# Gate matrices as one float32 product of two VectorE-built operands, and an earlier copy and addition in each expert tile's turn

**Profile.** One profiled execution on the slowest core, in us unless ns is written; L12 is line 12 of the kernel. 1 busy time (PEld: TensorE's weight loads), 2 busy tenths in 40 slices (PEclk: granted clock), 3 DMA queues, 4 the chain that ended last, 5 costly groups with the idle time before them and its releaser, 6 DMA issues.

```text
span 2668.0 us, 37571 instructions
## 1 busy us (share of the span) xinstructions
PE 2379.7 (89%) x14455; PEld 2001.3 (75%) x14455; DVE 1605.1 (60%) x1803; ACT 1057.6 (40%) x1276; POOL 410.4 (15%) x179
## 2 busy tenths in 40 slices
PE   6489999488757959999898989999999999999997
PEld 2189999355545959888777878788888888888885
DVE  0277766533417757767888688645555555555555
ACT  1156687111103333454454544444433333333333
POOL 0000000265411000000444455600000000000000
PEclk9799999799967989999999999999999999999998
DMA  9544543388745734456566698685666666666662
GB/s 379 246 156 174 180 167 142 118 323 302 282 170 221 252 127 170 158 195 213 162 219 211 220 335 290 240 287 180 228 250 232 232 235 235 233 233 233 233 233 109
DMA packets 135238, 587.11 MB, mean 220 GB/s; under 512 B 11708, under 2 KB 61252, under 8 KB 75368
## 3 DMA queue, kind: packets, MB, share of 16 engines
q1 hardware_dynamic: 124928, 530.43, 55.6%
q0 software_dynamic: 10224, 55.51, 5.8%
HBM read 540.08 MB, written 45.80 MB: 220 GB/s over the span
## 4 chain that ended last, share of the span: by engine, by line
PE 78%; DMA 6%; DVE 6%; issue 5%; ACT 3%; POOL 2%; SPq 1%; DVEq 0%; ACTq 0%; POOLq 0%
PE ps L519 75%; DVE sb L1367 4%; DMA sb<-in_w_ada 3%; PE ps L554 2%; ACT sb L1075 1%; POOL sb L2099 1%; DMA sb<-in_peer_v,sb 1%; DMA a_dram<-sb 1%; DVE sb L1373 1%; DVE sb L1370 1%; DMA sb<-rows_dram 0%; SPq L443 0%; PE ps L522 0%; POOL sb L2194 0%; PE ps L908 0%
## 5 line engine op out<-in xcount | busy, mean ns | idle before, releaser
L519 PE MATMUL ps<-sb,sb 128*128 128x512 f32 (+7 forms) x13386 | 2235.1, 328 | 200.5 <-DVE sb L1367 124.0
L519 PEld LDWEIGHTS ps<-sb,sb 128*128 128x128 f32 (+1 forms) x13386 | 1956.7, 187 | 523.7 <-issue 176.8
L1367 DVE TENSOR_TENSOR sb<-sb,sb 128x2048 fp32r<-128x2048 f32 (+13 forms) x652 | 1182.3, 1834 | 625.5 <-ACT sb L1075 599.9
L1075 ACT CAST sb<-sb 128x2048 fp32r<-128x2048 f32 x340 | 647.8, 1906 | 939.6 <-PE ps L519 939.2
L2099 POOL TENSOR_TENSOR sb<-sb,sb 128x1024 f32<-128x1024 f32 (+3 forms) x93 | 320.5, 3456 | 580.9 <-DVE sb L1367 510.2
L554 PE MATMUL ps<-sb,sb 128*32 128x512 f32 x768 | 117.9, 709 | 32.8 <-DMA sb<-in_w_ada 21.8
L1367 DVE TENSOR_TENSOR sb<-sb,ps 128x256 f32<-128x256 f32 (+3 forms) x193 | 92.9, 486 | 87.6 <-PE ps L519 81.7
L1367 DVE TENSOR_TENSOR sb<-ps,sb 128x256 f32<-128x256 f32 (+7 forms) x54 | 18.8, 378 | 160.1 <-PE ps L519 154.5
L1373 DVE SCALAR_TENSOR_TENSOR sb<-sb,sb,sb 128x288 f32<-128x288 f32 (+3 forms) x192 | 86.8, 475 | 22.0 <-DMA sb<-v_dram 4.5
L554 PEld LDWEIGHTS ps<-sb,sb 128*32 128x32 f32 x768 | 18.5, 119 | 81.3 <-DMA sb<-in_w_ada 50.8
L1279 ACT COPY sb<-ps 128x512 f32<-128x512 f32 x64 | 66.6, 1155 | 22.8 <-DMA g_dram<-sb 22.8
(11 more groups left out here) (163 smaller groups left out, 604.1 us busy)
## 6 DMA issues: line engine op xcount, KB each, us to landing
sb<-in_peer_u SPq DMA_DIRECT2D x128, 1024.0 KB, 5.1
sb<-in_peer_v SPq DMA_DIRECT2D x128, 1024.0 KB, 5.2
sb<-in_w_ada SPq DMA_DIRECT2D x96, 1024.0 KB, 7.8
sb<-in_w_in SPq DMA_DIRECT2D x52, 1024.0 KB, 4.7
sb<-in_w_out SPq DMA_DIRECT2D x16, 1024.0 KB, 4.9
sb<-in_w_q SPq DMA_DIRECT2D x16, 1024.0 KB, 4.8
a_dram<-sb SPq DMA_DIRECT2D x128, 128.0 KB, 5.1
g_dram<-sb SPq DMA_DIRECT2D x8, 2048.0 KB, 12.2
```

What stands on the lines that cost most here:

```text
L519: return pe.matmul(out, l, r, start=start, stop=stop)
L1075: act.copy(whi[:, slot % 2], wring[:, slot]).then_inc(sem("hi_ready"), 1)
L1367: return dve.tensor_tensor(out, x, y, op)
```

**Starting point.**

| what | before |
|---|---|
| time, median of 3 | 2675.65 us |
| profiled execution, its own time | 2669.56 us |
| its span | 2668.0 us |
| granted TensorE clock, mean over the span | 0.947 of full speed |
| TensorE matmul busy | 2379.7 us, 89% |
| VectorE busy | 1605.1 us, 60% |
| ScalarE busy | 1057.6 us, 40% |
| GpSimd busy | 410.4 us, 15% |

**Task.**

```python
eid = i1 * PEER_NKEYS + i2
gate = jax.nn.softmax(cv, axis=-1)
a = jnp.einsum('td,thkd->thk', xb, u_tab[eid])
coef = (gate * jax.nn.gelu(a.astype(jnp.float32), approximate=False)).astype(xb.dtype)
return jnp.einsum('thk,thkd->td', coef, v_tab[eid])
```

**Modification.** VectorE writes both operands in float32: the first one-hot by one comparison over 8 tokens, and the second with the gate multiplied in, by one `tensor_scalar` (compare, then multiply, both with a column of scalars) for each token. TensorE makes one float32 product per token in place of three bfloat16 ones. The split of the gate in three parts (`gate_parts`) and the multiplication on GpSimd (`gate_rows`) are gone; GpSimd keeps the gathers for the sample tokens. Apart from that, ScalarE's `half` goes ahead of its cast, and VectorE's `add_halves` ahead of the retrieval piece and of `low`, in each u tile's turn.

```diff
-        Aoh = take_b(2, GT, 128)
+        Aoh = take(2, GT, 128)
-        Boh = take_b(2, GT, 3, 128)
+        Boh = take(2, GT, 128)
...
                 for j in range(GT):
-                    for part in range(3):
-                        last = mm(ps[:, 2 + 2 * b + j // 4, (j % 4) * P:(j % 4 + 1) * P], Aoh[:, b, j, :],
-                                  Boh[:, b, j, part, :], part == 0, part == 2)
+                    last = mm(ps[:, 2 + 2 * b + j // 4, (j % 4) * P:(j % 4 + 1) * P], Aoh[:, b, j, :], Boh[:, b, j, :])
                 last.then_inc(sem("g_ps"), 1)
...
             for u in range(NE):
-                high_u(u)
                 if u >= 1:
                     half(u - 1)
+                high_u(u)
                 if u >= 2:
                     gelu(u - 2)
...
-            def gate_parts(t):
-
-                t0 = (t - 1) * P
-                dve.wait_ge(sem("tk_ready"), 3 * t + 3)
-                for part in range(3):
-                    link(dve.tensor_copy(gp[:, t0:t0 + P, part], gT[:, t0:t0 + P]))
-                    if part < 2:
-                        link(tt(gT[:, t0:t0 + P], gT[:, t0:t0 + P], gp[:, t0:t0 + P, part], ALU.subtract))
-                dve.sem_inc(sem("gp_ready"), 1)
-
             def one_hots(g):
 
                 b, t0 = g % 2, g * GT
                 if g >= 2:
                     dve.wait_ge(sem("g_ps"), g - 1)
-                tt(Soh[:, b], over(iota, GT), over(i2T[:, t0:t0 + GT], P, 2), ALU.is_equal).then_inc(sem("soh_ready"), 1)
+                dve.wait_ge(sem("tk_ready"), 6 if g < NG // 2 else 9)
                 tt(Aoh[:, b], over(iota, GT), over(i1T[:, t0:t0 + GT], P, 2), ALU.is_equal).then_inc(sem("aoh_ready"), 1)
+                for j in range(GT):
+                    last = ts(Boh[:, b, j, :], iota, i2T[:, t0 + j:t0 + j + 1], gT[:, t0 + j:t0 + j + 1], ALU.is_equal, ALU.mult)
+                last.then_inc(sem("boh_ready"), 1)
...
             for u in range(NE):
+                if u >= 1:
+                    add_halves(u - 1)
                 next(found, None)
                 low(L_E + u + 1, (u + 1) % SLOTS)
-                if u >= 1:
-                    add_halves(u - 1)
             add_halves(NE - 1)
...
-            def gate_rows(g):
-
-                b, t0 = g % 2, g * GT
-                pool.wait_ge(sem("soh_ready"), g + 1 + past("soh_ready"))
-                tt(Boh[:, b], over(Soh[:, b], 3, 2), over(gp[:, t0:t0 + GT, :], P, 3), ALU.mult).then_inc(sem("boh_ready"), 1)
-
...
-            for g in range(NG):
-                if g == NG // 2:
-                    pool.wait_ge(sem("gp_ready"), 2 + past("gp_ready"))
-                gate_rows(g)
-                if g == 17:
...
+            for b in range(TS):
+                if b >= 2:
+                    pool.wait_ge(sem("dots"), b - 1 + past("dots"))
+                sample_up(b)
```

More of the change, by code:

```diff
@@ L86 @@
     "ss_ready": ("o_ps", 4), "ss_sum": ("qkp_ready", 1), "rstd_ready": ("qk_ps", 1),
-    "eid_ready": ("kq_ready", 1), "soh_ready": ("vns_ready", 1),
+    "eid_ready": ("kq_ready", 1),
     "coef_hi": ("exp_ready", 1), "dots": ("raw_zero", 1), "wide_ps": ("conv_done", 36),
@@ L92 @@
     "rn_read": ("dm_sub", 4),
-    "xs_kept": ("ygate_ready", 1), "comb_done": ("vrow_ready", 1), "g_stored": ("o_ready", 1), "qs_ready": ("qk_ready", 4), "gp_ready": ("xdt_ready", 1), "coef_read": ("rv0_ready", 4),
+    "xs_kept": ("ygate_ready", 1), "comb_done": ("vrow_ready", 1), "g_stored": ("o_ready", 1), "qs_ready": ("qk_ready", 4),  "coef_read": ("rv0_ready", 4),
 }
@@ L349, in build @@
         i1T, i2T, gT = take(T), take(T), take(T)
-        gp = take_b(T, 3)
         sv_s, siu_s = take(6, 16), take(1, 16).bitcast(U32)
@@ L359, in build @@
         assert left[0] <= xT_off
-        Soh = view(qst_off, 2, GT, 128, of=BF16)
         qTs = view(oh_off, 16, TS)
@@ L2006, in retrieval @@
                     yield
-                gate_parts(1)
                 yield
@@ L2017, in retrieval @@
                     yield
-                gate_parts(2)
                 yield
@@ L2238, in sample_down @@
                 gather(vg[b % 4], a["peer_v"], b).then_inc(sem(f"ld_vg{b % 4}"), 16)
-            pool.wait_ge(sem("gp_ready"), 1 + past("gp_ready"))
-            for g in range(NG):
-                if g == NG // 2:
-                    pool.wait_ge(sem("gp_ready"), 2 + past("gp_ready"))
-                gate_rows(g)
-                if g == 17:
[L2246 to L2261, removed]
+            pool.wait_ge(sem("hs_stored"), 16 + past("hs_stored"))
+            pool.wait_ge(sem("eid_ready"), 1 + past("eid_ready"))
+            pool.wait_ge(sem("top_done"), 3)
+            for b in range(TS):
+                if b >= 2:
+                    pool.wait_ge(sem("dots"), b - 1 + past("dots"))
+                sample_up(b)
+            for b in range(TS):
+                pool.wait_ge(sem("dots"), (TS if b in (1, 3) else TS - 1) + past("dots"))
+                if b >= 4:
+                    pool.wait_ge(sem("comb_done"), b - 3 + past("comb_done"))
                 sample_down(b)
```

**Outcome.** New time over old: 0.9879, so faster.

The changed kernel takes 2640.56 us, the median of 4 runs (2638.92 to 2646.5), against 2674.15 us for the kernel before, measured again beside it. The ratio is 0.9879 with a 95% interval of 0.986 to 0.9898: 33.6 us less. The profiled execution took 2641.76 us, and its span is 2640.2 us.

A forecast was written before the change was run, and what follows sets the result against it. The prediction took TensorE to bound the u tiles' stage, idling there for VectorE. It summed 38 us of idle time and 10 us of clock less 4 us of product to 44 us less: 2632 us, range 2617 to 2652 us.

The forecast's parts named there:

- Main cause: In the u tiles' stage, without GpSimd's multiplication, VectorE's `low` should fall from 3.34 us in the mean to about 2.3 us.
- The change takes this away twice: u tiles: `low` falls to about 2.3 us; copy and addition first free the PSUM bank about 1 us after tile's end.
- Idle time that comes back: TensorE idles 44 us from 1250 to 1800 us; about 38 us of it was expected back.
- The float32 product: Gate products on TensorE: 8 float32 ones take 1.63 us against 1.51 us for 24 bfloat16 ones, 4 us more over 32 groups.
- the forecast's slower outcome: Gate products holding TensorE 397 ns each, not 203 ns: kernel at about 2705 us; chance of over 0.2% slower 0.04.
- Clock: In the u tiles' stage, running without gaps raises the granted clock from 0.96 to 0.98 towards 1.00, perhaps 10 us gained.
- VectorE's new one-hots: In a gate group's turn on VectorE: 1.2 us for the first operand, 1.2 to 2.4 us for the second.

**Why the prediction was right, and where it was wrong.**

The kernel was forecast at 2632 us, within 2617 to 2652 us, and took 2640.56 us: 33.6 us faster where 44 us was forecast. The main cause is that GpSimd's multiplication, which stopped VectorE while it ran, is gone. The sum of the forecast, 38 us of idle time and 10 us of clock less 4 us of product, came out in the stage of the u tiles as 30.7 and 11.7 less 11.5 us. One of its terms rests on a misread row, and the second way in which the change was to help brought nothing.

- **Main cause, right.** The gain was to come from taking GpSimd's multiplication away, since VectorE's subtraction of the weights' high part took 3.34 us in the mean with it. It takes 2.29 us now, and TensorE's idle time between 1250 and 1800 us went from 43.9 to 13.2 us. The new gate build alone, with ScalarE's copy and VectorE's addition where they were, took 2638.42 us, the whole gain. With a multiplication of the old size put back on GpSimd, whose result nobody used, the same kernel took 2690.58 us and TensorE idled 45.7 us again. It is GpSimd's being busy beside VectorE that costs, 52 us here, and not a wait for its result. In the kernel before, 24 of TensorE's waits, 35.2 of its 43.9 us, end at an addition directly behind a stopped subtraction.
- **"The change takes this away twice", wrong.** The earlier copy and addition were to free the PSUM bank about 1 us after a tile's end, whatever the subtraction takes. With the new build they changed nothing that can be measured (ratio 0.9879 to the kernel before with them, 0.9885 without). Alone, on the kernel before, they made it 2744.66 us, 2.6% slower. The step left out that TensorE needs the subtraction's result too, for the products with the low part. The bank did come free in time; but in the new order the subtraction stood right behind GpSimd's start and took 7.40 us in every group (2.29 us undisturbed), and TensorE waited for the low part, 26 times and 60.7 us in all. In the old order VectorE didn't want to subtract in the first 1.34 to 5.86 us of each multiplication, and this part cost nothing. The prediction took contention as a price per subtraction; it is a price for each stretch in which both want to run.
- **Idle time that comes back, sized too high.** Forecast 38 us, as long as TensorE had waited for VectorE; measured 43.9 - 13.2 = 30.7 us. Those waits are gone, and 5.9 us for rows of the sample tokens with them, but new ones came. The addition now comes so early that it waits for the store of the tile three before, 96.5 us in all against 1.1 us in the kernel before, and up to 14.5 us behind a 2 MB store of gate matrices; three of these waits hold TensorE for 11.6 of its 13.2 us. With a fourth result buffer this wait fell to 1.8 us and TensorE's idle time to 5.1 us (2632.71 us, not clearly faster). In the old order, with three buffers, VectorE waited 2.1 us for this store.
- **The float32 product, sized too low, and kept near by luck.** Forecast 4 us more over 32 groups, from 203 ns for one product. The turns show 1.78 us for 8 of them, 222 ns each; the same reading of the kernel before (6.98 us for a tile with a group, 5.56 us without) gives 1.42 us for 24 bfloat16 ones. That is 0.36 x 32 = 11.5 us more. Each product computed twice lengthened such a tile by another 1.79 us. The 203 ns came from 32 records with 6.5 us of busy time. They are 16 products, as the loop that makes them has 16 steps, so a product took 406 ns there; and 26 of the records stand in a stretch in which the granted clock was 0.50:

```profile
1082.40:1088.00 5.60, 5.60 (x26) 5.60 (x27) 5.50 (x4) 0.00 (x0) 0.00 (x0) 0.50 0.40 126
```

  Two errors cancelled, a record taken for a product and a time read mostly at half the clock: at a granted clock of 1.00 two records of the changed kernel take the 222 ns. The mean of 397 ns for one record, on which the forecast's slower outcome hung, is no time in which TensorE is held.
- **Clock, about right.** Forecast 10 us. From 1250 to 1480 us, where the gaps are gone, the granted clock is 1.00 and was 0.97. The tiles' stage became 30.9 us shorter; -30.7 us of idle time and +11.5 us of product leave -11.7 us of this. The granted clock from 1250 to 1800 us, read in three stretches, accounts for an estimated 16.1 - 6.8 = 9.3 us (each stretch times what its clock lacks to 1.00). That the rest of the gain is the clock is worked out and not shown by a run. A stretch without gaps wasn't always at 1.00: with the new build alone TensorE has none from 1660 to 1800 us, at 0.98.
- **VectorE's new one-hots, near the top of the estimate.** Eight `tensor_scalar` take 2.14 us, forecast 1.2 to 2.4 us; VectorE is busy 174.6 of 230 us from 1250 to 1480 us, where it was 199.4 us, and has room for them.

**What to carry to other kernels.**

An instruction moved off a full engine to GpSimd isn't free for VectorE: look at the end times of both, and if VectorE's instruction ends a fixed time after GpSimd's, it was standing still, and the same work on VectorE itself may be cheaper (here 2.14 us of `tensor_scalar` in place of 3.0 us of standing in the mean, 97 us over 32 groups). Test each half of a two-part change by itself: one half was worth all of it, and the other, worth nothing beside it, would have cost 2.6% alone. Before an instruction is moved to the head of an in-order engine's turn, list what else it waits for, and what the instructions that it overtakes hold up; here a store's landing, hidden while the addition came last, became a new stop.

**What the runs showed of the hardware.**

- VectorE and GpSimd exclude each other for whole instructions. The subtraction (two SBUF inputs) ended 2.15 us after GpSimd when it began 2.78 us before GpSimd's end, and 2.14 us after when it began 5.26 us before; it was one or the other in all 64 multiplications of the kernel before and of the one with the new order alone. Alone it takes 2.29 us.
- Float32 `tensor_scalar` with one tensor and two scalar columns is stopped too: of eight in a row, each 0.34 us by itself, the one that began beside a GpSimd multiplication of 3.62 us took up to 3.67 us, and the one beside the next, of 1.90 us, took 2.06 us. The addition with one input in PSUM never ran beside GpSimd's multiplication in these kernels, so they don't show whether it would be stopped.
- A comparison that had begun 0.16 us before GpSimd kept its 1.22 us. GpSimd's multiplication took 6.22 us there and 3.62 + 1.90 = 5.52 us in two pieces that began elsewhere; whether the difference is GpSimd waiting for the comparison wasn't tried.
- A 2 MB store held up what SyncE issued next, and more so beside other traffic. In the changed kernel the next 1 MB load took 0.77 to 2.01 us to issue behind the first four such stores, and 6.13, 7.31 and 4.60 us behind the next three, which stand among the sample tokens' gathers, and 2.58 us behind the last; otherwise it is 0.34 us. A 128 KB store behind it landed after 12.96 us where the median is 5.2 us. In the kernel before, four such stores with no gathers near cost nothing (0.34 to 0.35 us), so what the store does alone and what the gathers add stays open.
- Float32 products of 128 x 128 x 128 stand as two matmul records each: 222 ns of TensorE for one at a granted clock of 1.00, and 26 records in 5.6 us, about 430 ns for one, at 0.50.
